# A decoder trunk's gates: the low-rank product from whole fp32 activations, in eight products a tile instead of sixteen

## The chip, the cores and the metric

The kernel runs on the 8 NeuronCores of one Trainium2 chip. Each core computes 128 of the 1024 rows of the output and the cores exchange nothing. The metric is the device time of the slowest core in microseconds (us). TensorE does the matrix products, VectorE, ScalarE and GpSimd the elementwise work, and SyncE (SP) issues nearly all transfers from HBM, in the order of its program.

## The reference

Two pre-RMSNorm residual layers on x of 1024 rows by 1024 features, each with a token mixer and a SwiGLU feed-forward layer, and a final RMSNorm. Layer 0's mixer is gated linear attention, and the change lies in its decay gates:

```
proj  = h @ w_in                        # q, k, v, g_out, and 16 columns a_lr
log_a = log_sigmoid(a_lr @ w_gate2 + b_gate) / 16
bcum  = cumsum(log_a)                   # inside a chunk
state = exp(sum log_a) * state + (k * exp(blast - bcum)).T @ v
```

`h` is the normalised x times a gain. `a_lr`, the low-rank product, is `h` (rows x 1024) by 16 columns of `w_in`; a second product with `w_gate2` (16 x 512) makes the gates of 512 key features. Layer 1's mixer is a chunked gMLP. All data are fp32.

## The kernel before

Each core owns one tile of 128 rows (tile 0) and needs the state that the up to seven tiles before it leave (tiles 1 to 7). It walks through all eight tiles for keys and gates, sums their decayed contributions, and then computes values, attention, the output projection, the feed-forward layer, the gMLP and the second feed-forward layer for its own tile alone. These later stages take their weights from one stream of units of 1 MB (`dram["w"]`, `load_unit`), twelve buffers deep; a buffer is loaded again when TensorE has used it.

Most products take operands of type fp32r, and nearly every fp32 operand is cut in two of these: ScalarE writes the high part (`high`, `xs_hi`, `a_hi`), VectorE subtracts it for the low part (`low`, `xs_lo`, `a_lo`), and `product` adds high by high, high by low and low by high, three products for one. A few small products run on plain fp32 operands instead, among them the level scores of the attention (L747, L749) and the heads' outputs (L785, L786).

For each tile i, features of the rows across partitions (`xt`) are loaded by `load_xt(i)` into one of two buffers `xt_raw`. The gain is multiplied in there, by VectorE for tiles 0 and 1 (semaphores `own_gained`, `x1_gained`, `xg_done`), by GpSimd (`gain_x`, L1686) for the others. ScalarE (L992) and VectorE (L1313) cut it into `xt_hi(i)` and `xt_lo(i)`. TensorE then runs `low_rank(i)` (L614): with the stationary operand `wa_parts` (16 high and 16 low columns of the weight, cut on the chip from `wa_stage`) it multiplies the high and the low part of the tile, for each of the 8 groups of 128 features, into 32 rows of PSUM. It raises `al_ready`. ScalarE and VectorE cut the result into `al_parts`, `gate(i)` (L646) multiplies with the gate weights, and log-sigmoid, its sums over rows (`decay_sums`, `carry`, L660), the exponential (`decay`, L1052) and the scaled keys follow on ScalarE and VectorE. `keys(i)` multiplies the same `xt` parts with the key weights, `state_sum` the scaled keys with the rows x.

The order on every engine is written out by hand; an engine waits in its program's order, and so does SP's queue. SP's program begins with the gains and the first halves of `xt` of tile 0 and the key weights, `load_xt(1)`, `wa`, the gate weights `wg`, then `load_xt(2)`, the rows of tile 1 (`load_x(1)`), the gate bias, the rows of tile 0, and the query weights (units 0 and 1, in halves). TensorE begins with products of zeros (L695), tile 0's keys, `low_rank(0)`, `low_rank(1)`, `keys(1)`, `gate(1)`, `low_rank(2)`, half of `keys(2)`, `gate(0)`, the rest of `keys(2)`, and the query panel.

Of the kernel before, what the change touches and what calls it, by code (L numbers as in the profile page):

```python
# [21 lines left out]
FR = mybir.dt.float32r  # L22
U8 = mybir.dt.uint8
ALU = mybir.AluOpType
# [3 lines left out]
P = 128  # L28
# [3 lines left out]
KT = D // P  # L32
# [140 lines left out]
def build_program(nc, names):  # L173
# [3 lines left out]
    with ExitStack() as top:  # L177
        def sem(name):
            return top.enter_context(nc.semaphore(name))

        def place(name, at, shape, dt=F32):
            return nc.alloc_sbuf_tensor_at(name, shape, dt, offset=at)
# [75 lines left out]
        bcum = place("bcum", G_AT + 60 * KB, [P, BANK])  # L258
        g_nat = place("g_nat", G_AT + 62 * KB, [P, D])
        masks = place("masks", G_AT + 66 * KB, [P, len(LEVELS) + 1, P], U8)  # L260
        wa_stage = place("wa_stage", G_AT + 67 * KB, [P, KT, RANK])
        wa_parts = place("wa_parts", G_AT + 67 * KB + 512, [P, KT, 2 * RANK], FR)
        al_parts = place("al_parts", G_AT + 68 * KB + 512, [6 * RANK, P], FR)
        square_junk = place("square_junk", G_AT + 52 * KB, [P, D])
        o_junk = place("o_junk", G_AT + 48 * KB, [P, HEADS, DV])
# [35 lines left out]
        xt_ld = [sem(f"xt_ld_{s}") for s in range(2)]  # L301
        x_ld = [sem(f"x_ld_{s}") for s in range(2)]
        x_half_ld = [sem(f"x_half_ld_{s}") for s in range(4)]
        consts_set, tri_cut, wa_hi_done, wa_lo_done, wg_hi_done, wg_lo_done = (
            sem(n) for n in ("consts_set", "tri_cut", "wa_hi_done", "wa_lo_done", "wg_hi_done", "wg_lo_done"))
        xg_done, xt_hi_done, xt_lo_done, squared, ms_done, rstd_done = (
            sem(n) for n in ("xg_done", "xt_hi_done", "xt_lo_done", "squared", "ms_done", "rstd_done"))
        al_ready, al_hi_done, al_lo_done, k_ready, k_kept, z_ready, z_done, z_abs, z_exp, z_ln = (
# [37 lines left out]
        def f32(ap):  # L346
            return ap.bitcast(F32)
# [27 lines left out]
        def xt_hi(i):  # L375
            return a_hi[:, :, :] if i == 0 else xs_hi[:, i % 2, :, :]

        def xt_lo(i):
            return a_lo[:, :, :] if i == 0 else xs_lo[:, i % 2, :, :]
# [21 lines left out]
        def key_bank(i):  # L401

            return (3, 4, 1)[i] if i < 3 else 4

        def low_rank_at(i):

            return ps[0:2 * RANK, 5 if i else 2, 0:P]
# [4 lines left out]
        def w_hi(u):  # L412
            return high[u % HI_SLOTS][:, :]
# [4 lines left out]
        def panel(ap, width):  # L418
            return ap.rearrange("p (k c) -> p k c", c=width)
# [5 lines left out]
        def turn_of(i):  # L425

            return {0: 1, 1: 0}.get(i, i)
# [33 lines left out]
        def product(pe, out, s_hi, s_lo, m_hi, m_lo, first, last):  # L461
            pe.matmul(out, s_hi, m_hi, start=first, stop=False)  # L462
            pe.matmul(out, s_hi, m_lo, start=False, stop=False)  # L463
            return pe.matmul(out, s_lo, m_hi, start=False, stop=last)  # L464
# [31 lines left out]
        def _(sp):  # L496
            def load_unit(u):
                if st.before[u] is not None:
                    sp.wait_ge(unit_used, st.before[u] + 1)
                elif st.slot[u] == RAW_SLOTS - 1:  # L500

                    sp.wait_ge(xt_lo_done, TILES)
                elif st.slot[u] >= GLA_SLOTS:

                    sp.wait_ge(u_summed, TILES - 1 + min(2 * (st.slot[u] - GLA_SLOTS + 1), TILES - 1))
                sp.dma_start(w_raw(u), dram["w"][u]).then_inc(w_ld[st.slot[u]], 16)

            def load_xt(i):

                if i >= 2:  # L510
                    sp.wait_ge(xt_lo_done, i - 1)
                sp.dma_start(xt_raw[:, i % 2, :, :], dram["xt"][i]).then_inc(xt_ld[i % 2], 16)

            def load_x(i):
# [18 lines left out]
            for i in range(2):  # L533
                load_unit_half(EARLY_ORDER[1], i)
            load_xt(1)
            sp.dma_start(wa_stage[:, :, :], dram["wa"]).then_inc(wa_ld, 16)
            sp.dma_start(wg_stage[:, :], dram["wg"]).then_inc(wg_ld, 16)
            load_xt(2)
            load_x(1)
# [50 lines left out]
        def _(pe):  # L590
# [23 lines left out]
            def low_rank(i):  # L614
                if i >= 2:
                    pe.wait_ge(al_lo_done, turn_of(i - 1) + 1)
                for kt in range(KT):
                    if i == 1:
                        pe.wait_ge(x1_lo if kt < KT // 2 else xt_lo_done, 1 if kt < KT // 2 else 2)
                    pe.matmul(low_rank_at(i), wa_parts[:, kt, :], xt_hi(i)[:, kt, :], start=kt == 0, stop=False)  # L620
                    mm = pe.matmul(low_rank_at(i), wa_parts[:, kt, :], xt_lo(i)[:, kt, :], start=False,
                                   stop=kt == KT - 1)
                mm.then_inc(al_ready, 1)

            def keys(i, tiles=range(KT)):
                if i >= 3:
                    pe.wait_ge(k_kept, i)
                for kt in tiles:
                    u = st.units["a", "k", 0][kt // 4]
                    if i == 0:  # L630
                        wait_early_unit(u, kt % 4)
                        if kt == 0:
                            pe.wait_ge(own_lo, 1)
                        if kt == 4:
                            pe.wait_ge(xt_lo_done, 1)
                    mm = product(pe, ps[:, key_bank(i), :], xt_hi(i)[:, kt, :], xt_lo(i)[:, kt, :], panel(w_hi(u), BANK)[:, kt % 4, :],
                                 panel(w_lo(u), BANK)[:, kt % 4, :], kt == 0, kt == KT - 1)
                    if i == TILES - 1 and kt % 4 == 3:
                        mm.then_inc(unit_used, 1)
                if i < TILES - 1 and tiles[-1] == KT - 1:  # L640
                    mm.then_inc(k_ready, 1)
# [53 lines left out]
                mm = pe.matmul(ps[:, 7, :], zeros[:, 0:P], zeros[:, :], start=True, stop=True)  # L695
            mm.then_inc(warmed, 1)
            keys(0)
            pe.wait_ge(wa_lo_done, 1)
            low_rank(0)
            low_rank(1)  # L700
            keys(1)
            pe.wait_ge(wg_lo_done, 1)
            gate(1)
            pe.wait_ge(xt_lo_done, 3)
            low_rank(2)
            keys(2, range(KT // 2))
            gate(0)
            keys(2, range(KT // 2, KT))
# [1 line left out]
            gate(2)  # L710
            decay_sums(1)
            for i in range(3, TILES):
                pe.wait_ge(xt_lo_done, i + 1)
                low_rank(i)
                if i == 3:
                    keys(i, range(KT // 2))
                    carry(1)
                    own_turned()
                    keys(i, range(KT // 2, KT))
                else:  # L720
                    keys(i)
                    carry(i - 2)
                decay_sums(i - 1)
                gate(i)
                if i == 3:
                    pe.wait_ge(qk_kept, 2)
                    pe.wait_ge(cum_kept, 1)
                state_sum(i - 2, 0)
# [249 lines left out]
        def _(act):  # L978
# [81 lines left out]
                cut_hi_half(act, EARLY_ORDER[0], i)  # L1060
            for i in range(2):
                cut_hi_half(act, EARLY_ORDER[1], i)
            act.wait_ge(wa_ld, 16)
            nc.scalar.activation(wa_parts[:, :, 0:RANK], wa_stage[:, :, :], ACT.Copy).then_inc(wa_hi_done, 1)
            for i in range(2):
                act.wait_ge(xg_done if i else x1_gained, 1)
                nc.scalar.activation(xt_hi(1)[:, features_half(i), :], xt_raw[:, 1, features_half(i), :], ACT.Copy
# [242 lines left out]
        def _(dve):  # L1310
# [71 lines left out]
            cut_lo_half(dve, EARLY_ORDER[0], 1)  # L1382
            for i in range(2):
                cut_lo_half(dve, EARLY_ORDER[1], i)
            dve.wait_ge(wa_hi_done, 1)
            nc.vector.tensor_tensor(wa_parts[:, :, RANK:], wa_stage[:, :, :], f32(wa_parts[:, :, 0:RANK]), ALU.subtract
                                    ).then_inc(wa_lo_done, 1)
            dve.wait_ge(xt_ld[1], 16)
            for i in range(2):
                nc.vector.tensor_tensor(xt_raw[:, 1, features_half(i), :], xt_raw[:, 1, features_half(i), :],  # L1390
# [456 lines left out]
```

## Time and profile before

| What | Value |
|---|---|
| median of 3 runs (lowest to highest) | 496.74 us (495.03 to 496.81) |
| the profiled execution | 497.44 us, of which the span of the slowest core's instructions is 495.7 us |
| spans of the 8 cores | 491.7 to 495.7 us |
| TensorE (PE) busy | 480.0 us, 97% of the span |
| VectorE (DVE) busy | 402.6 us, 81% |
| ScalarE (ACT) busy | 351.8 us, 71% |
| moved from and to HBM | 136.92 MB, 276 GB/s over the span |
| mean granted TensorE clock, slowest core | 0.996 of full speed |

The profile is of one execution, on its slowest core (core 7). PE is a matmul, PEld the load of its stationary operand, which overlaps it; SPq is SP's queue of transfers. Lines such as L620 are those of the listing. Matmuls are pipelined, so the time from one start to the next, not the duration that a row shows, is what one costs in a run of them. "Idle before" is how long the engine had waited, with what ended the wait.

### The profile page before, as it was taken

What the parts mean: (1) busy time and instruction counts of PE and PEld (TensorE: products, weight loads), DVE (VectorE), ACT (ScalarE), POOL (GpSimd) and SP (SyncE); (2) the same over time, 40 slices, a digit from 0 to 9 for tenths busy, and PEclk for the clock granted to TensorE, in tenths of its full rate; (3) what the DMA queues carried; (4) which work ended last, traced back from release to release, by engine and by line L of the source; (5) the groups of instructions that cost most, each with busy time, mean ns of one, the idle gap of its engine ahead of it and who ended that gap; (6) DMA issues with size and microseconds to landing.
All of it is one profiled execution on the core that took longest, in us unless ns stands there. A gap on an engine that the chain in (4) does not pass through costs nothing.

```text
span 495.7 us, 6167 instructions; the slowest of 8 cores (491.7 to 495.7 us)
## 1 busy us (share of the span) xinstructions
PE 480.0 (97%) x2335; PEld 391.7 (79%) x2335; DVE 402.6 (81%) x384; ACT 351.8 (71%) x393; POOL 58.3 (12%) x60
## 2 busy tenths in 40 slices
PE   8887999999999999999999999999999999999995
PEld 3665788888889977888889878887888778888893
DVE  3557778675588479999979799998999899998783
ACT  3456779754853569877778599886778499777751
POOL 0114222212510015001002020200000020000000
PEclk9999999999999999999999999999999999999998
DMA  7892554646895399999999999999999999999911
GB/s 205 232 295 91 208 225 163 218 129 247 238 322 184 124 307 306 334 343 350 341 337 337 327 342 338 345 340 331 344 338 334 336 342 346 339 338 332 333 65 44
DMA packets 22734, 136.92 MB, mean 276 GB/s; under 512 B 2704, under 2 KB 3216, under 8 KB 8112
## 3 DMA queue, kind: packets, MB, share of 16 engines
q1 hardware_dynamic: 22432, 135.76, 81.7%
q0 software_dynamic: 272, 0.75, 0.5%
q8 instruction: 19, 0.31, 0.2%
q14 instruction: 11, 0.09, 0.1%
HBM read 135.98 MB, written 0.52 MB: 275 GB/s over the span
## 4 chain that ended last, share of the span: by engine, by line
PE 56%; issue 21%; DVE 11%; ACT 5%; DMA 4%; POOL 1%; SPq 1%; POOLq 0%; ACTq 0%; DVEq 0%
PE ps L462 17%; PE ps L464 17%; PE ps L463 16%; DVE low L442 5%; DMA raw<-w 3%; ACT high L437 2%; DMA xt_raw<-xt 2%; PE ps L747 1%; DVE low L455 1%; DVE a_lo L1530 1%; PE ps L792 1%; PE ps L905 1%; POOL nrstd L1729 1%; DVE vt L1569 0%; PE ps L873 0%
## 5 line engine op out<-in xcount | busy, mean ns | idle before, releaser
L442 DVE TENSOR_TENSOR low<-raw,high 128x2048 fp32r<-128x2048 f32 x113 | 257.9, 2319 | 4.4 <-ACT high L437 4.3
L437 ACT ACTIVATE high<-raw 128x2048 fp32r<-128x2048 f32 x114 | 215.7, 1916 | 23.1 <-PE ps L464 13.4
L462 PE MATMUL ps<-high,a_hi 128*128 128x512 f32 (+1 forms) x352 | 137.6, 391 | 3.4 <-DVE low L455 3.0
L464 PE MATMUL ps<-high,a_lo 128*128 128x512 f32 (+1 forms) x352 | 134.2, 381 | 0.0
L463 PE MATMUL ps<-low,a_hi 128*128 128x512 f32 (+1 forms) x352 | 133.8, 380 | 0.0
L462 PEld LDWEIGHTS ps<-high,a_hi 128*128 128x128 f32 x352 | 66.2, 188 | 19.4 <-DVE low L455 4.8
L464 PEld LDWEIGHTS ps<-high,a_lo 128*128 128x128 f32 x352 | 66.2, 188 | 13.2
L463 PEld LDWEIGHTS ps<-low,a_hi 128*128 128x128 f32 x352 | 66.3, 188 | 12.1 <-issue 0.2
L462 PE MATMUL ps<-high,ht_hi 128*128 128x512 f32 x136 | 54.6, 402 | 0.5 <-DVE low L442 0.5
L464 PE MATMUL ps<-high,ht_lo 128*128 128x512 f32 x136 | 53.7, 395 | 0.0
L463 PE MATMUL ps<-low,ht_hi 128*128 128x512 f32 x136 | 53.6, 394 | 0.0
L462 PEld LDWEIGHTS ps<-high,ht_hi 128*128 128x128 f32 x136 | 25.6, 188 | 6.7 <-DVE low L442 1.0
L1729 POOL TENSOR_TENSOR nrstd<-nms,minus_half 128x1 f32<-128x1 f32 x4 | 8.2, 2052 | 192.2 <-DVE nms L1547 192.2
L464 PEld LDWEIGHTS ps<-high,ht_lo 128*128 128x128 f32 x136 | 25.6, 188 | 6.0
L463 PEld LDWEIGHTS ps<-low,ht_hi 128*128 128x128 f32 x136 | 25.6, 189 | 5.5
L462 PE MATMUL ps<-high,xs_hi 128*128 128x512 f32 x56 | 22.5, 402 | 0.0
L462 PE MATMUL ps<-kd,xa_hi 128*128 128x512 f32 x56 | 22.2, 397 | 0.0
L464 PE MATMUL ps<-high,xs_lo 128*128 128x512 f32 x56 | 22.1, 395 | 0.0
L463 PE MATMUL ps<-low,xs_hi 128*128 128x512 f32 x56 | 22.1, 394 | 0.0
L464 PE MATMUL ps<-kd,xa_lo 128*128 128x512 f32 x56 | 21.9, 391 | 0.0
L1191 ACT ACTIVATE a_hi<-ps,cols 128x128 fp32r<-128x128 f32 x32 | 9.1, 368 | 17.8 <-PE ps L792 17.8
L463 PE MATMUL ps<-kd,xa_hi 128*128 128x512 f32 x56 | 21.8, 389 | 0.0
(188 smaller groups left out, 620.5 us busy)
## 6 DMA issues: line engine op xcount, KB each, us to landing
raw<-w SPq DMA_DIRECT2D x114, 1024.0 KB, 17.6
raw<-w SPq DMA_DIRECT2D x8, 512.0 KB, 13.1
xt_raw<-xt SPq DMA_DIRECT2D x7, 512.0 KB, 9.3
xr<-x SPq DMA_DIRECT2D x7, 512.0 KB, 4.7
xr<-x SPq DMA_DIRECT2D x7, 256.0 KB, 5.4
xt_raw<-xt SPq DMA_DIRECT2D x2, 256.0 KB, 6.4
h<-x SPq DMA_DIRECT2D x1, 512.0 KB, 12.6
mask_stage<-level_masks SPq DMA_DIRECT2D x1, 512.0 KB, 5.7
```

Source lines behind the costliest of these rows:

```text
L437: nc.scalar.activation(w_hi(u), w_raw(u), ACT.Copy).then_inc(hi_done, 1)
L442: nc.vector.tensor_tensor(w_lo(u), w_raw(u), f32(w_hi(u)), ALU.subtract).then_inc(lo_done, 1)
L455: nc.vector.tensor_tensor(w_lo(u)[:, unit_half(i)], w_raw(u)[:, unit_half(i)], f32(w_hi(u)[:, unit_half(i)]), ALU.subtract).then_inc(lo_do ...
L462: pe.matmul(out, s_hi, m_hi, start=first, stop=False)
L463: pe.matmul(out, s_hi, m_lo, start=False, stop=False)
L464: return pe.matmul(out, s_lo, m_hi, start=False, stop=last)
L747: mm = pe.matmul(level_scores(n)[:, hd, :, :], z, level(z, b)[:, :, 1, :], start=True, stop=True)
L792: mm = pe.transpose(turned_at(kt), source[:, tile(kt)], ident[:, :])
L905: mm = pe.transpose(ps[:, 6, tile(k)], source[:, tile(k)], ident[:, :])
L1191: nc.scalar.activation(a_hi[:, kt, :], turned_at(kt), ACT.Copy, scale=column(GAIN[n] + kt)).then_inc(a_hi_done, 1)
L1530: nc.vector.scalar_tensor_tensor(out=a_lo[:, kt, :], in0=turned_at(kt), scalar=column(GAIN[n] + kt), in1=f32(a_hi[:, kt, :]), op0=ALU.mult ...
L1729: nc.gpsimd.tensor_tensor(nrstd[:, n - 1:n], nms[:, n - 1:n], minus_half[:, 0:1], ALU.pow).then_inc(n_rstd, 1)
```

## The change

The low-rank product reads the scaled tile `xt_raw` itself, uncut, in plain fp32, and the weight `wa_wide` in plain fp32, 16 columns and 16 columns of zeros, padded on the host. So a tile takes 8 products, and the weight is not cut on the chip. Since TensorE now reads `xt_raw`, the transfer that refills its buffer waits for `al_ready` too, and so does the unit whose buffer lies over it. The products wait for the scaling (`own_gained`, `x1_gained`, `xg_done`) and no longer for the cuts; the waits for the cuts stand ahead of the keys. `low_rank(2)` and those of tiles 3 to 7 stand ahead of these waits.

```diff
-        wa_stage = place("wa_stage", G_AT + 67 * KB, [P, KT, RANK])
-        wa_parts = place("wa_parts", G_AT + 67 * KB + 512, [P, KT, 2 * RANK], FR)
+        wa_wide = place("wa_wide", G_AT + 67 * KB + 512, [P, KT, 2 * RANK])
...
 def load_unit(u):
                     sp.wait_ge(xt_lo_done, TILES)
+                    sp.wait_ge(al_ready, TILES)
...
 def load_xt(i):
                 if i >= 2:
                     sp.wait_ge(xt_lo_done, i - 1)
+                    sp.wait_ge(al_ready, i - 1)
                 sp.dma_start(xt_raw[:, i % 2, :, :], dram["xt"][i]).then_inc(xt_ld[i % 2], 16)
...
-            sp.dma_start(wa_stage[:, :, :], dram["wa"]).then_inc(wa_ld, 16)
+            sp.dma_start(wa_wide[:, :, :], dram["wa"]).then_inc(wa_ld, 16)
...
 def low_rank(i):
                 if i >= 2:
                     pe.wait_ge(al_lo_done, turn_of(i - 1) + 1)
+                if i >= 2:
+                    pe.wait_ge(xg_done, i)
                 for kt in range(KT):
+                    if i == 0:
+                        pe.wait_ge(own_gained, 1 + kt // (KT // 2))
                     if i == 1:
-                        pe.wait_ge(x1_lo if kt < KT // 2 else xt_lo_done, 1 if kt < KT // 2 else 2)
-                    pe.matmul(low_rank_at(i), wa_parts[:, kt, :], xt_hi(i)[:, kt, :], start=kt == 0, stop=False)
-                    mm = pe.matmul(low_rank_at(i), wa_parts[:, kt, :], xt_lo(i)[:, kt, :], start=False,
+                        pe.wait_ge(x1_gained if kt < KT // 2 else xg_done, 1)
+                    mm = pe.matmul(low_rank_at(i), wa_wide[:, kt, :], xt_raw[:, i % 2, kt, :], start=kt == 0,
                                    stop=kt == KT - 1)
                 mm.then_inc(al_ready, 1)
...
 def keys(i, tiles=range(KT)):
+                    if i == 1:
+                        pe.wait_ge(x1_lo if kt < KT // 2 else xt_lo_done, 1 if kt < KT // 2 else 2)
...
             keys(0)
-            pe.wait_ge(wa_lo_done, 1)
+            pe.wait_ge(wa_ld, 16)
             low_rank(0)
...
             gate(1)
+            low_rank(2)
             pe.wait_ge(xt_lo_done, 3)
-            low_rank(2)
...
             for i in range(3, TILES):
+                low_rank(i)
                 pe.wait_ge(xt_lo_done, i + 1)
-                low_rank(i)
...
-            act.wait_ge(wa_ld, 16)
-            nc.scalar.activation(wa_parts[:, :, 0:RANK], wa_stage[:, :, :], ACT.Copy).then_inc(wa_hi_done, 1)
...
-            dve.wait_ge(wa_hi_done, 1)
-            nc.vector.tensor_tensor(wa_parts[:, :, RANK:], wa_stage[:, :, :], f32(wa_parts[:, :, 0:RANK]), ALU.subtract
-                                    ).then_inc(wa_lo_done, 1)
...
-        "wa": np.ascontiguousarray(i["a_w_in"][0][:, oa:oa + RANK].reshape(KT, P, RANK).transpose(1, 0, 2)),
+        "wa": np.pad(i["a_w_in"][0][:, oa:oa + RANK].reshape(KT, P, RANK).transpose(1, 0, 2), ((0, 0), (0, 0), (0, RANK))),
```

## Rows read from the trace of the kernel before

**Rows 1.** The page, busy us of each engine with its share of the span.

```profile
PE 480.0 (97%) x2335; PEld 391.7 (79%) x2335; DVE 402.6 (81%) x384; ACT 351.8 (71%) x393; POOL 58.3 (12%) x60
```

**Rows 2.** Waits of TensorE: whole span (first), 51 to 490 us (others): total, times, longest.

```profile
PE ps L462 <- DVE low L455: 3.0, 3, 1.5
...
PE ps L660 <- ACT eb L1052: 1.6, 1, 1.6
PE ps L462 <- DVE low L442: 0.9, 3, 0.5
```

**Rows 3.** Timeline of TensorE before 51 us: start, us, what, idle before.

```profile
1.46 10.75 PE L695 MATMUL ps<-zeros 128*128 128x512 f32 x18 [1.46 <-DVE zeros L1374]
...
19.52 0.22 PE L620 MATMUL ps<-a_hi,wa_parts 128*32 128x128 f32 x1
...
32.86 0.48 PE L646 MATMUL ps<-wg_parts,al_parts 96*128 96x512 f32 x1 [1.49 <-DVE zb L1335]
...
50.55 0.50 PE L660 MATMUL ps<-la_hi,causal_r 128*128 128x512 f32 x1 [1.60 <-ACT eb L1052]
```

**Rows 4.** The chain that ended last, 14 to 51 us: start, us, what.

```profile
14.55 14.72 DMA raw<-w
29.30 1.07 ACT high L450
...
50.01 0.50 ACT eb L1052
```

**Rows 5.** Timeline of SP's queue: start of the issue, its us, what is issued.

```profile
6.28 0.60 SPq L537 DMA_DIRECT2D wg_stage<-wg  x1
12.15 0.34 SPq L512 DMA_DIRECT2D xt_raw<-xt  x1
...
14.55 3.57 SPq L525 DMA_DIRECT2D raw<-w  x4
...
58.91 0.43 SPq L512 DMA_DIRECT2D xt_raw<-xt  x1
```

**Rows 6.** Instructions on the tile wa_parts: ns min/median/max, start us.

```profile
L1064 ACT ACTIVATE wa_parts<-wa_stage x1: 309/309/309, 17.7 to 17.7; 128x128 fp32r<-128x128 f32 x1
```

**Rows 7.** Timeline of TensorE, tile 4's first and last of 16 records, and what follows.

```profile
59.10 0.22 PE L620 MATMUL ps<-xs_hi,wa_parts 128*32 128x128 f32 x1
...
60.00 0.22 PE L621 MATMUL ps<-xs_lo,wa_parts 128*32 128x128 f32 x1
60.06 0.44 PE L462 MATMUL ps<-high,xs_hi 128*128 128x512 f32 x1
```

**Rows 8.** Plain fp32 products: TensorE's timeline (two rows), the chain (last row).

```profile
155.24 1.05 PE L749 MATMUL ps<-q_t,k_t 128*128 128x128 f32 x8
156.05 0.47 PE L462 MATMUL ps<-high,a_hi 128*128 128x512 f32 x1
...
161.77 0.43 PE ps L785 x2
```

**Rows 9.** Transfers issued at 6.28, 48.24 and 58.91 us: the last number is us to landing.

```profile
wg_stage<-wg SPq DMA_DIRECT2D x1, 192.0 KB, 12.7
xr<-x SPq DMA_DIRECT2D x1, 512.0 KB, 5.0
xt_raw<-xt SPq DMA_DIRECT2D x1, 512.0 KB, 7.1
```

**Rows 10.** Busy time by stretch: after POOL come granted clock, DMA share, GB/s.

```profile
27.00:30.00 3.00, 3.00 (x26) 2.55 (x25) 0.00 (x0) 0.70 (x1) 0.00 (x0) 1.00 1.00 345
200.00:300.00 100.00, 100.00 (x476) 82.85 (x475) 92.32 (x62) 78.88 (x70) 8.65 (x3) 1.00 1.00 338
490.00:493.00 3.00, 0.00 (x0) 0.00 (x0) 1.75 (x5) 1.44 (x3) 0.55 (x1) 0.79 0.00 0
```

**Rows 11.** Timelines of ScalarE and GpSimd, tile 6's first cut and its scaling.

```profile
73.08 1.06 ACT L992 ACTIVATE xs_hi<-xt_raw 128x1024 fp32r<-128x1024 f32 x1
...
67.44 1.89 POOL L1686 TENSOR_TENSOR xt_raw<-xt_raw,cols 128x1024 f32<-128x1024 f32 x1
```

More of the change, by code:

```diff
@@ L303, in build_program @@
         x_half_ld = [sem(f"x_half_ld_{s}") for s in range(4)]
-        consts_set, tri_cut, wa_hi_done, wa_lo_done, wg_hi_done, wg_lo_done = (
-            sem(n) for n in ("consts_set", "tri_cut", "wa_hi_done", "wa_lo_done", "wg_hi_done", "wg_lo_done"))
+        consts_set, tri_cut, wg_hi_done, wg_lo_done = (
+            sem(n) for n in ("consts_set", "tri_cut", "wg_hi_done", "wg_lo_done"))
         xg_done, xt_hi_done, xt_lo_done, squared, ms_done, rstd_done = (
```

## The prediction

> **What bounds the kernel now.** I read the page's busy times first, then the waits of TensorE, then its timeline over the gates' stage, then the chain that ended last, SP's timeline, and the landings of single transfers. TensorE is busy for 97% of the span [rows 1], so the question is where its 3% of idle lies. In the stretch from 51 to 490 us the two largest groups of waits are one of 1.6 us, which is the wait that ends at 50.55 us and is only counted there, and one of 0.9 us in three pieces [rows 2]; so behind 50.55 us TensorE stands idle for about 1 us in 440. So there are two regimes. From 50.55 us on TensorE's own work sets the end, and a microsecond of work added to it there is a microsecond of time. Before 50.55 us it does not: TensorE has gaps such as the 1.49 us ahead of tile 0's gate product and the 1.60 us ahead of the first carry [rows 3]. What ends last there is seen in the chain: a weight transfer (the first half of unit 0, the query weights) issued at 14.55 us lands at 29.3, ScalarE cuts it, and from there ScalarE and VectorE work in a row until the decay exponential at 50.01 us lets TensorE go at 50.55 [rows 4]. So before 50.55 us the end is set by when that transfer lands, 21.3 us ahead of the carry.
>
> The issue order on SP decides that landing. SP starts `xt` of tile 2 only at 12.15 us, because it waits there for the second cut of tile 0; behind it in the same queue stand the rows of tile 1, the gate bias, the rows of tile 0 and then the query weights at 14.55 [rows 5].
>
> **The change, part by part.**
>
> *Removed.* ScalarE's cut of `wa` takes 0.31 us at 17.7 us [rows 6], and VectorE's subtraction of the same tile goes with it. Both engines are done with that stretch before the query weights land at 29.3 us [rows 4], so I count nothing; if that cover were gone the gain could be 0.3 us, as their tile 1 work behind it would start that much earlier. The doubled `wa` transfer (64 KB more) delays what follows it in the queue by 0.3 us at the 229 GB/s worked out below. The queue behind it will be empty before the next issue, so this too counts nothing.
>
> *The products themselves.* Now a tile takes 16 records of 128 columns, from 59.10 to 60.06 us: 0.96 us [rows 7], 0.06 each. After, a tile has 8 products of plain fp32 operands. The trace has such products: four of 128x128 by 128 columns stand as 8 records and take 155.24 to 156.05, 0.101 us a record; one of 256 columns is two records and takes 0.43, so 0.215 a record and 0.108 for 128 columns [rows 8]. So an fp32 product is two records, each at half the pace of the present ones, and 8 products are again 16 records: 16 x 0.101 = 1.62 us to 16 x 0.108 = 1.72 us. No row has a 32-column stationary operand in plain fp32; below, the cost is bounded by the present 0.06 a product if the narrow operand made it a single pass (8 x 0.06 = 0.48 us), above by 1.72. I take 1.72, because the two fp32 rows, of 128 and 256 columns, agree on the pace per column to 7%: +0.76 us a tile.
>
> Tiles 4 to 7 lie behind 50.55 us, where TensorE has no idle time: 4 x 0.76 = +3.0 us. Tiles 0 to 3 lie before it. Tile 3's 0.76 goes into the 1.60 us wait at 50.55; tiles 0 to 2 add 2.3 us ahead of the wait for tile 0's gate product, which the next item makes longer by more than that. If that cover were gone they would cost 2.3 - 1.5 = 0.8 us there.
>
> *The added waits on SP.* The transfer of tile i's `xt` now also waits until TensorE has finished the low-rank product of tile i-2, as that product reads the raw buffer. For tile 2 this is the product of tile 0, which starts at 19.52 us [rows 3], behind tile 0's keys, whose weights' landing is untouched. It ends at 19.52 + 1.72 = 21.24, with 0.2 us until its last result is out: SP goes on at 21.45, not 12.15. Everything behind it in the queue goes with it, 9.3 us later: tile 1's rows, the gate bias, tile 0's rows, the query weights.
>
> What of the 9.3 us reaches the path? Today the queue is full: the gate weights, issued at 6.28 us, land 12.7 later at 18.98 [rows 5, 9], and from there to 29.27 the five transfers of 0.52, 0.52, 0.26, 0.52 and 0.52 MB (2.36 MB) take 10.3 us, 229 GB/s. After the change the queue runs dry at about 19 us and restarts with a 0.5 MB transfer, which alone takes 5.0 us from issue to landing [rows 9]: 26.45 us. The other 1.84 MB at 229 GB/s take 8.0 us: landing at 34.45, +5.2 us. The bound below is the pace of the stretch 27 to 30 us, 345 GB/s [rows 10]: 5.3 us, landing at 31.75, +2.5. I take +5.2, since the same transfers in the same order ran at 229. All that follows (cut, gate, decay) is a row of ScalarE and VectorE work behind that landing, so the carry moves from 50.55 to about 55.7 us.
>
> The Trainium skill ("DMA: Bandwidth & Descriptors", Specifications) puts the limit of one core at about 358 GB/s of HBM. By that, an estimate, the landing would be near 31.6 us and the sum 3 us less than mine; the rows just named decide for me.
>
> *The later waits on SP* (tiles 3 to 7, and unit 14 behind tile 7). Queued behind each are the next rows of x and one weight unit, all of which wait today for VectorE's cuts of x anyway. The tightest I checked is tile 6: issued at 58.91 today [rows 5], it would wait for tile 4's product, 59.10 + 5.2 + 1.72 + 0.2 = 66.2; landing 7.1 later [rows 9], 73.3. GpSimd's scaling, at 67.44 today, would have run at 72.6, so it is 0.7 us late and done at 75.2; ScalarE's cut at 73.08 today would come at 78.3 [rows 11]. Hidden by 3 us; without that slack, 0.7.
>
> *The waits on the scaled activations on TensorE* are not new time: the cuts that it waits for today come after the scaling. For tile 2 the scaled tile is there at 26.45 + 1.9 = 28.3, about when TensorE reaches it.
>
> **Sum.** +5.2 (the landing) + 3.0 (tiles 4 to 7) = +8.2 us, from 497.4 (the profiled execution, 495.7 of span and 1.7 around it) to 505.6. That execution is 0.7 us above the median of the runs, 496.74, so I expect 504.9, 1.6% more. A change of under 0.5% (2.5 us) can hardly be told from none here.
>
> **The rivals.**
>
> *The queue catches up.* The restarted queue runs at 345 GB/s, since nothing else is in flight: +2.5 + 3.0, 502.2. For it: that pace is reached at 27 to 30 us. Against it: the same transfers took 10.3 us with a full queue. Chance 0.15.
>
> *The product is not four times as dear.* If 32 stationary columns made each fp32 product one record of 0.06, tiles 4 to 7 would gain 4 x 0.48 = 1.9 us instead of losing 3.0. With +5.2 from the landing: 500.0. Against it: the number of records followed the type, not the shape, in both fp32 rows. Chance 0.06.
>
> *The clock falls.* TensorE will wait for tile 0's gate product from about 33.5 to 38.0 us. In the trace, the stretch 490 to 493 us, with TensorE idle, has a mean granted clock of 0.79 [rows 10]: it fell from 2.4 to 1.2 GHz after the last product. At the start of the kernel 18 records of 512 columns, 18 x 0.43 = 7.7 us at the pace of [rows 8], took 10.75 [rows 3], so coming from idle costs about 3 us. Behind 38 us the gaps that remain before the carry (1.60 - 0.76 = 0.8, and 1.5 of the 3.0 us of waits for cut weights, whose longest, 1.5, lies earlier [rows 2]) would take 2.3 of the 3; if they take nothing, +3.0: 507.9. It decides once those gaps are used up. The Trainium skill ("TensorE: Matmul & The Clock Gate", "Why this matters for your kernels") warns of idle gaps between bursts of products for this reason. Chance 0.09.
>
> *The weight stream takes it all back: no change.* From 200 to 300 us the DMA engines are busy for 1.00 of the time, at 338 GB/s [rows 10]. If the stream, and not TensorE, set the pace there, a stage in front of it that is 8 us longer would only let the stream run ahead, and the time would stay at 496.7. It decides if the later weight issues don't move with TensorE. Against it: TensorE waits for a cut weight for 0.9 us in all behind 51 us [rows 2], and its records fill the stretch; so at most 0.9 of the 8.2 us can be taken back. Chance 0.08, of which 0.02 for a gain of over 0.5%, through the removed cuts and waits.
>
> **How the numbers follow.** My own case, both terms within their bounds, has 0.62, and gives 503.5 to 506.5. The first three rivals are slower too: 0.62 + 0.15 + 0.06 + 0.09 = 0.92 slower, 0.06 within 0.5%, 0.02 faster. The range goes from the landing's and the product's lower bounds taken together (+2.5 + 4 x 0.66 = +5.1, so 501.8, less 0.8 for the spread of the runs) to the clock's case: 501.0 to 508.0.
>
> **What would show it.** In the new profile: SP's issue of `xt` of tile 2 near 21.4 us, not 12.15; a hole in the DMA share between 19 and 24 us; the query weights' landing between 31.7 and 34.5 us; TensorE's wait for tile 0's gate product three times as long; the carry near 55.7 us; 16 records a tile at 0.107 us, and each tile from 4 on 0.76 us longer; behind the last tile, every stage shifted by one and the same 8 us. I am wrong if the landing does not move, if a tile's products stay under 1.2 us, or if the shift shrinks between 100 us and the end.

## The result and the profile after

The change makes the kernel slower: 506.74 us as the median against 496.77 for the kernel before on the same chip, ratio 1.0208 with a 95% interval of 1.0175 to 1.024. The profiled execution took 507.06 us, its slowest core (core 2) a span of 505.3; before it was 497.44 and 495.7. The forecast was 504.9 in a range of 501.0 to 508.0, so +8.2 us was expected in the profiled execution and +9.6 came. One run of each kernel, 3 to 4% longer than its others, is not in the ratio.

I read the new profile in the order of the rows of before. First the page's busy times, which answer to [rows 1]:

```profile
PE 489.0 (97%) x2335; PEld 398.6 (79%) x2335; DVE 400.2 (79%) x383; ACT 352.3 (70%) x392; POOL 56.8 (11%) x60
```

TensorE is still busy for 97% and has as many records as before, 2335: eight fp32 products leave sixteen records. Its busy time grew by 9.0 us, but that is no measure of the cost of the product, as records are longer behind a wait (0.50 us for 0.39) and at the halved clock (0.63 us). Next TensorE's waits over the whole span (total, times, longest), which answer to [rows 2]:

```profile
PE ps L652 <- DVE zb L1339: 4.7, 1, 4.7
PE ps L461 <- DVE low L454: 2.1, 1, 2.1
...
PE ps L461 <- DVE low L441: 1.0, 3, 0.5
PE ps L666 <- ACT eb L1058: 0.6, 1, 0.6
```

The wait for tile 0's gate is now 4.7 us, where [rows 3] had 1.49, and the wait at the first carry fell from 1.6 to 0.6 us. Where these lie is seen in TensorE's timeline (start, us, what, idle before), against [rows 3, 7]:

```profile
19.78 3.68 PE L625 MATMUL ps<-xt_raw,wa_wide 128*32 128x128 f32 x32
...
39.00 0.77 PE L652 MATMUL ps<-wg_parts,al_parts 96*128 96x512 f32 x1 [4.65 <-DVE zb L1339]
...
56.00 0.50 PE L666 MATMUL ps<-la_hi,causal_r 128*128 128x512 f32 x1 [0.55 <-ACT eb L1058]
...
64.32 0.39 PE L463 MATMUL ps<-kd,xa_lo 128*128 128x512 f32 x1
64.64 1.93 PE L625 MATMUL ps<-xt_raw,wa_wide 128*32 128x128 f32 x16
66.50 0.50 PE L461 MATMUL ps<-high,xs_hi 128*128 128x512 f32 x1
66.84 0.39 PE L462 MATMUL ps<-low,xs_hi 128*128 128x512 f32 x1
...
76.17 1.93 PE L625 MATMUL ps<-xt_raw,wa_wide 128*32 128x128 f32 x16
```

The carry moved from 50.55 to 56.00 us, by 5.45. A tile's product now goes from 64.64 to 66.50, 1.86 us in place of 0.96, and the tiles stand 11.53 us apart (64.64 to 76.17); before, their first low-rank products stood 10.46 apart (59.10, 69.56, 80.02, 90.48). The chain that ended last (start, us, what) and SP's timeline show where the first shift is from, against [rows 4] and [rows 5]:

```profile
24.01 11.41 DMA raw<-w
35.44 1.06 ACT high L449
...
55.46 0.49 ACT eb L1058
```

```profile
6.13 0.70 SPq L538 DMA_DIRECT2D wg_stage<-wg  x1
21.81 0.34 SPq L513 DMA_DIRECT2D xt_raw<-xt  x1
...
24.01 2.47 SPq L526 DMA_DIRECT2D raw<-w  x4
...
66.65 0.33 SPq L513 DMA_DIRECT2D xt_raw<-xt  x1
```

SP issues tile 2's activations at 21.81 us, not 12.15, and the query weights at 24.01, not 14.55. They land 11.41 us later and ScalarE cuts them from 35.44 on, in place of 29.30. The stretches of the same core (busy time of PE, PEld, DVE, ACT and POOL, then granted clock, DMA share, GB/s) answer to [rows 10]:

```profile
18.00:21.00 3.00, 2.80 (x17) 2.27 (x18) 2.87 (x6) 1.75 (x3) 0.00 (x0) 1.00 0.00 0
21.00:24.00 3.00, 3.00 (x26) 2.72 (x25) 0.45 (x1) 0.47 (x2) 0.00 (x0) 1.00 0.21 22
24.00:27.00 3.00, 3.00 (x15) 2.40 (x14) 0.28 (x1) 0.06 (x1) 0.61 (x1) 1.00 1.03 339
27.00:30.00 3.00, 3.00 (x17) 2.27 (x16) 0.59 (x1) 1.31 (x2) 1.28 (x1) 1.00 0.86 96
...
36.00:39.00 3.00, 0.00 (x1) 0.03 (x1) 2.37 (x4) 1.97 (x4) 0.00 (x0) 0.66 1.06 313
39.00:42.00 3.00, 3.00 (x7) 2.42 (x8) 2.43 (x4) 2.36 (x5) 0.00 (x0) 0.50 0.90 286
```

There is the hole: no byte from 18 to 21 us and 22 GB/s up to 24. After the longer wait the granted clock fell to 0.50, which is 1.2 of 2.4 GHz.

The profile holds one execution of each core, so I took four marks on all eight cores: ScalarE's first cut of the query weights (the landing), the first carry, the first product of the stage behind the gates (`zz`), and the end. In the kernel after, that cut waits for the transfer in every core; in the kernel before, in three of the sixteen cores, it starts 0.6 to 1.0 us after the transfer has landed, right behind ScalarE's earlier work, as in five cores of the runs below with a third buffer. Mean over the cores, least and greatest in brackets, us:

| kernel | landing | carry | carry to `zz` | `zz` to the end |
|---|---|---|---|---|
| before | 27.0 (24.8 to 29.3) | 47.9 (45.8 to 50.6) | 76.2 | 369.4 (368.8 to 371.1) |
| before, on another chip | 26.3 (23.9 to 27.5) | 47.1 (45.0 to 48.1) | 76.2 | 369.5 (368.8 to 371.8) |
| after | 32.6 (30.3 to 35.4) | 53.3 (50.8 to 56.0) | 80.5 | 368.9 (368.8 to 369.1) |
| after, on another chip | 32.6 (31.1 to 35.3) | 53.4 (51.6 to 55.9) | 80.5 | 369.3 (368.8 to 371.0) |

So the whole change lies in two terms, the carry (+5.5 and +6.3 in the two pairs) and the stretch from the carry to `zz` (+4.3, within 0.1 us in every core). Behind `zz` nothing is given back and nothing is added.

### The profile page after: what moved, and what is told of

Its sections match the earlier page's. It is cut to its first block, busy times and chain, and to the rows that moved or that the text cites. A ratio compares the mean times of both kernels' runs of the same rounds, so it can differ in the third digit from the quotient of the medians.

```text
span 505.3 us, 6177 instructions; the slowest of 8 cores (500.1 to 505.3 us)
## 1 busy us (share of the span) xinstructions
PE 489.0 (97%) x2335; PEld 398.6 (79%) x2335; DVE 400.2 (79%) x383; ACT 352.3 (70%) x392; POOL 56.8 (11%) x60
## 4 chain that ended last, share of the span: by engine, by line
PE 48%; issue 22%; DVE 17%; ACT 6%; DMA 5%; SPq 1%; POOL 1%; POOLq 0%; ACTq 0%; DVEq 0%
PE ps L461 14%; PE ps L463 14%; PE ps L462 13%; DVE low L441 10%; DMA raw<-w 5%; ACT high L436 2%; PE ps L625 2%; PE ps L753 1%; DVE low L454 1%; DVE vt L1567 1%; DVE vt L1570 1%; DVE vstat L1560 1%; DVE a_lo L1531 1%; ACT high L449 1%; PE ps L798 1%
## 5 line engine op out<-in xcount | busy, mean ns | idle before, releaser
L461 PEld LDWEIGHTS ps<-high,a_hi 128*128 128x128 f32 x352 | 66.2, 188 | 17.8 <-DVE low L454 3.1
L463 PEld LDWEIGHTS ps<-high,a_lo 128*128 128x128 f32 x352 | 66.2, 188 | 13.2
L461 PE MATMUL ps<-high,xs_hi 128*128 128x512 f32 x56 | 23.7, 424 | 0.0
```

## The experiments

The theory: the carry is late because tile 2's activations wait on SP for tile 0's product, and the query weights wait behind them; the second term is the fp32 products of tiles 4 to 7, 0.76 us each for the pace of their records and some 0.3 us each that I had not priced. Rivals: the clock's fall costs something; the landing does not depend on the place in the queue; the 0.3 us comes from the changed place of TensorE's waits and not from the product. Six of the kernels (the first four below and the last two) ran on a chip that granted a mean clock of only 0.84 to 0.86 from 200 us to 490 us, where the kernel before took 529 us, so each ratio is against the kernel before on the same chip, and the marks up to `zz` are compared.

**A buffer of its own for tile 2.** The change whole, but tile 2's activations go to a third buffer, so that SP does not wait for them (all that read them take them from there):

```diff
+        xt_two = place("xt_two", X_AT + 24 * KB, [P, KT, P])
...
+        def xt_of(i):
+            return xt_two[:, :, :] if i == 2 else xt_raw[:, i % 2, :, :]
...
-                if i >= 2:
+                if i >= 3:
                     sp.wait_ge(xt_lo_done, i - 1)
                     sp.wait_ge(al_ready, i - 1)
-                sp.dma_start(xt_raw[:, i % 2, :, :], dram["xt"][i]).then_inc(xt_ld[i % 2], 16)
+                sp.dma_start(xt_of(i), dram["xt"][i]).then_inc(xt_two_ld if i == 2 else xt_ld[i % 2], 16)
...
```

> The changed kernel with a third buffer for the activations of tile 2, so that their transfer waits for nothing and the queue behind it is issued at once; the fp32 products stay. Theory (two separate terms: 5.5 us from the late landing of the query weights, and about 1.07 us for each of tiles 4 to 7 from the products): the landing is back near 29 us, the first carry near 50.6 us, the period of tiles 4 to 7 still 11.5 us; total 496.8 + 4.3 = 501.1 us. Rival A (the products alone make the delay, the landing only uses up idle time): carry stays near 56 us, total about 506. Rival B (the landing alone): the tile period falls back to 10.5 us, total about 497.

Measured: 532.94 against 529.08 us, ratio 1.0085 [1.0046, 1.0125]. SP's timeline of its slowest core:

```profile
7.73 0.54 SPq L518 DMA_DIRECT2D xt_two<-xt  x1
...
9.99 3.46 SPq L531 DMA_DIRECT2D raw<-w  x4
```

The query weights are issued at 9.99 us, the landing is at 26.9 (24.5 to 28.3), and the carry at 48.0 (47.2 to 48.8), which is where the kernel before has it, although this chip granted core 2 a clock of only 0.81 from 39 to 48 us. The period of tiles 4 to 7 stays at 11.53. So the carry's term goes with the wait alone, and the +0.85% that stays (4.5 us of 529) is the other term.

**The waits alone.** The kernel before, with nothing of the change but SP's added waits:

```diff
                     sp.wait_ge(xt_lo_done, TILES)
+                    sp.wait_ge(al_ready, TILES)
...
                 if i >= 2:
                     sp.wait_ge(xt_lo_done, i - 1)
+                    sp.wait_ge(al_ready, i - 1)
```

> The kernel before, with its sixteen fp32r products, and only the two added waits of SP for the low-rank product. Theory: SP issues the activations of tile 2 near 20.8 us instead of 12.2, 1 us earlier than in the changed kernel because tile 0's products are 0.9 us shorter; the query weights land near 34.3 us, the first carry near 55.0 us, the tile period is 10.46 us as before; total 496.8 + 4.4 = 501.2 us, and with the first experiment the parts sum to the whole. Rival A (a late landing only uses up idle time): total 496.8. Rival C (the clock's fall in the longer wait costs time of its own): more than 501.2 by up to 1.9 us.

Measured: 534.55, ratio 1.0097 [1.0065, 1.0128]. SP's timeline and then the chain in the slowest core:

```profile
19.57 0.34 SPq L514 DMA_DIRECT2D xt_raw<-xt  x1
...
22.23 3.65 SPq L527 DMA_DIRECT2D raw<-w  x4
```

```profile
22.23 10.05 DMA raw<-w
...
32.30 1.07 ACT high L450
```

The cores' landing is at 31.8 (30.3 to 33.9) and the carry at 52.6 (50.9 to 55.5), 4.7 us later than in the kernel before, with the old products. The two terms, +0.97% here and +0.85% in the run above, add up to 1.8%; the change has 2.08%, and the intervals allow it. The later waits, for tiles 3 to 7, cost nothing here: six cores have the 76.2 us from the carry to `zz` that the kernel before has. Cores 6 and 7 have 78.8, without a wait of TensorE in that stretch: this chip granted core 6 a mean clock of 0.82 from 65 to 70 us and again from 110 to 120, where core 3 had 1.00.

**Products of 128 columns.** The change whole, but with a stationary operand of 128 columns; the 96 columns beside the 32 hold the weights of the next products, and nobody reads their rows of the result:

```diff
-        wa_wide = place("wa_wide", G_AT + 67 * KB + 512, [P, KT, 2 * RANK])
+        wa_wide = place("wa_wide", G_AT + 67 * KB, [P, (KT + 3) * 2 * RANK])
...
+        def low_rank_out(i):
+            return ps[:, 5 if i else 2, 0:P]
...
-                    mm = pe.matmul(low_rank_at(i), wa_wide[:, kt, :], xt_raw[:, i % 2, kt, :], start=kt == 0,
+                    mm = pe.matmul(low_rank_out(i), wa_wide[:, kt * 2 * RANK:kt * 2 * RANK + P], xt_raw[:, i % 2, kt, :], start=kt == 0,
...
```

> The changed kernel with a stationary operand of 128 columns (the 32 wanted and 96 more, whose output rows nobody reads) instead of 32. In the changed kernel a tile costs 1.86 us for 16 records (0.109 for each further record) plus about 0.1 us more at entry and at exit than before. Theory D (the narrow plain-fp32 stationary operand is not loaded ahead of the running product, and that is the unforeseen 0.3 us a tile): entry and exit fall to 0.23 and 0.31 us, a tile's low-rank part to about 1.75 us, the tile period to 11.2 us, total 506.7 - 1.3 = 505.4. Theory E (the type's switch or the order of the waits is the cause): the same entry as with 32 columns, total unchanged at 506.7. Theory F (the load of the stationary operand sets the pace): records slower than 0.109 us, total above 507.

Measured: 536.92, ratio 1.0153 [1.0117, 1.0188]. How the product is entered stands in the timeline of weight loads. First the kernel before and the kernel after at tile 4, then this run:

```profile
58.66 0.19 PEld L464 LDWEIGHTS ps<-kd,xa_lo 128*128 128x128 f32 x1
58.88 0.11 PEld L620 LDWEIGHTS ps<-xs_hi,wa_parts 128*32 128x32 f32 x1
```

```profile
64.10 0.19 PEld L463 LDWEIGHTS ps<-kd,xa_lo 128*128 128x128 f32 x1
64.64 1.67 PEld L625 LDWEIGHTS ps<-xt_raw,wa_wide 128*32 128x32 f32 x16 [0.35 <-issue]
66.50 0.19 PEld L461 LDWEIGHTS ps<-high,xs_hi 128*128 128x128 f32 x1 [0.20 <-issue]
```

```profile
62.43 0.19 PEld L466 LDWEIGHTS ps<-kd,xa_lo 128*128 128x128 f32 x1
62.66 1.99 PEld L628 LDWEIGHTS ps<-xt_raw,wa_wide 128*128 128x128 f32 x16
64.56 0.19 PEld L464 LDWEIGHTS ps<-high,xs_hi 128*128 128x128 f32 x1
```

Before, the first load of the product starts at 58.88, with the last value product, and the product follows 0.22 us later [rows 7]. After, the load starts at 64.64, only with its own product, 0.32 us after the last value product began at 64.32. With 128 columns it again starts with the last value product (62.66), and the product follows at 62.89. The period of tiles 4 to 7 falls from 11.53 to 11.26 us, 0.27 a tile. So fp32 alone does not do it, and 32 columns alone do not (the kernel before has them): the two together do. (The wider operand also fills 128 rows of the result instead of 32; these runs do not part the two.) The Trainium skill ("TensorE: Matmul & The Clock Gate", "Step-by-step: what each phase is for") says that TensorE pulls a weight load ahead of products in flight if it goes to other rows or to the background buffer. The first and the third of these traces show a load pulled ahead, the second does not, and no run here shows which of the two conditions it missed.

**Products in the gap.** The change whole, with 14 products whose result nobody reads ahead of tile 0's gate product, to keep TensorE from idling there:

```diff
             keys(2, range(KT // 2))
+            u = st.units["a", "k", 0][0]
+            for n in range(14):
+                pe.matmul(ps[:, 7, :], xt_hi(2)[:, 0, :], panel(w_hi(u), BANK)[:, 0, :], start=True, stop=True)
             gate(0)
```

> The changed kernel with 14 further products (about 3.3 us, into a bank that is written afresh later) in TensorE's wait of 4.65 us for tile 0's gate product, where the granted clock fell to 1.2 GHz and ten products after it took 0.43 us instead of 0.23. Theory: the clock does not fall, but the time is unchanged at 506.7 us and the carry stays at 56.0, since the 1.9 us are taken by TensorE's later wait for the carry. Rival C (the fall costs time): total lower by up to 1.9 us, 504.8.

Measured: 538.72, ratio 1.0168 [1.0133, 1.0204]. TensorE's timeline, then the stretches from 36 us:

```profile
34.30 3.44 PE L715 MATMUL ps<-high,xs_hi 128*128 128x512 f32 x14
39.36 0.47 PE L652 MATMUL ps<-wg_parts,al_parts 96*128 96x512 f32 x1 [1.62 <-DVE zb L1342]
...
46.60 0.50 PE L461 MATMUL ps<-high,a_hi 128*128 128x512 f32 x1 [1.22 <-DVE low L454]
```

```profile
36.00:39.00 3.00, 1.74 (x8) 1.07 (x6) 2.04 (x3) 2.34 (x4) 0.00 (x0) 1.00 0.96 341
39.00:42.00 3.00, 2.64 (x11) 2.18 (x12) 2.73 (x4) 2.00 (x3) 0.00 (x0) 1.00 1.01 363
```

The clock stays at 1.00 through the stretches where the kernel after had 0.66 and 0.50. In this slowest core the carry follows the landing by 20.58 us; in the kernel after, with the clock down, by 20.56; over the eight cores it is 20.6 to 21.4 and 20.6 to 21.3. So the fall of the clock costs nothing: ScalarE and VectorE set the carry, and what TensorE loses goes into waits that it has when the clock stays up, such as the 1.22 us for a cut weight at 46.60. The slowest core of the kernel after has no wait between tile 0's gate product and the carry.

**The buffer without the change.** The kernel before with the third buffer of the first run (the same lines):

> The kernel before, with its sixteen fp32r products, and a third buffer for the activations of tile 2, so that SP waits for nothing ahead of the query weights. Theory (the landing of the query weights sets the first 50 us): as in the first experiment the landing is near 26.8 us instead of 29.3, the first carry near 48.0 instead of 50.6 us; with the tile period unchanged at 10.46 us the total is 2.0 to 2.5 us below the kernel before, a ratio of 0.995 to 0.996. Rival A (the queue is full in the kernel before, so an earlier issue lands no earlier): carry at 50.6 us, ratio 1.000.

Measured: ratio 1.0001 [0.9983, 1.002]. In its slowest core the query weights are issued at 8.12 us, 6.4 earlier than in [rows 5], and ScalarE cuts them at 28.08:

```profile
8.12 19.94 DMA raw<-w
28.08 1.07 ACT high L455
```

Over the cores the landing is 26.0 us, against 26.3 and 27.0 without the buffer. The theory on record for this run (0.995 to 0.996) fell, and rival A held: the queue is full before the change, so an earlier issue only waits longer in it (19.94 us from issue to landing, where [rows 4] had 14.72). The added wait costs because it lets the queue run empty, not because 9 us of issue time are worth 9 us.

**Both mends.** The change with the third buffer and the 128 columns:

> The changed kernel with both mends: a third buffer for tile 2, and the stationary operand of 128 columns. Theory: the gains add up. Carry near 48.6 us, tile period 11.26 us, 3.2 us more than before for tiles 4 to 7 and 2.0 less from the landing: 1 to 2 us above the kernel before, a ratio of 1.002 to 1.006, and 1.1 us below the changed kernel with the third buffer alone. Rival: the fp32 products cost more than they show in the tile period, ratio 1.008 as with the third buffer alone.

Measured: 499.64, ratio 1.0077 [1.0056, 1.0097], where 1.002 to 1.006 was expected: the 2 us counted off there for an earlier landing did not come, as in the run above. Landing 26.4, carry 47.8, carry to `zz` 79.4 in every core: 3.2 us over the kernel before, which is 4 x 0.80 (the carry is 0.7 us over the 47.1 of the kernel before on the same chip). What is left is the pace of the fp32 records, the term as forecast.

**Both kernels again.** The kernel before and the kernel after as they are, beside the run above:

> The kernel before, unchanged, for its trace on the same chip as these experiments. Both theories: its first carry is within 0.5 us of 50.6 us and its tile period 10.46 us, as the chips differ only in later stages, where their granted clocks differ.

> The changed kernel, unchanged, for its ratio and trace on the same chip as these experiments. Theory: the two parts measured apart, 0.9% and 1.0%, add up to a ratio of 1.018 to 1.021; first carry near 56 us, tile period 11.53 us. Rival: the parts overlap, ratio 1.010 to 1.013.

Measured: 497.26 us for the kernel before, in a single run, and 508.16 for the kernel after, ratio 1.0225 [1.0196, 1.0254]. Their marks are in the table above. The core that ends last is another one each time: it is that with the latest landing (core 7 and core 2 first, core 1 after the change here), or one where TensorE waits once for 2.3 us for the low part of cut activations (`ht_lo`; core 2 of the kernel before here, 371.8 from `zz` to the end).

**Query weights first.** The kernel before, where SP issues the first half of the query weights ahead of the gate bias, the second half ahead of tile 0's rows, and tile 3's activations right behind these:

```diff
             load_x(1)
+            load_unit_half(EARLY_ORDER[2], 0)
             sp.dma_start(gate_bias[:, :], dram["gate_bias"].partition_broadcast(P)).then_inc(gate_ld, 16)
+            load_unit_half(EARLY_ORDER[2], 1)
             load_x(0)
-            for u in EARLY_ORDER[2:]:
-                for i in range(2):
-                    load_unit_half(u, i)
+            load_xt(3)
+            for i in range(2):
+                load_unit_half(EARLY_ORDER[3], i)
...
-            load_xt(3)
```

> The kernel before with its first loads in another order on SP: the first half of unit 0's query weights (sixteen transfers' worth of work that the first gate waits for) is issued right behind the activations of tile 2, ahead of the gate bias, tile 0's residual rows and the activations of tile 3. Nothing is left out. Theory (the landing of those weights sets the first 50 us in the kernel before as well, and the carry follows it by about 21 us in every core): the landing comes some 2 to 3 us earlier than the mean of 27 us over the cores before, the carry 2 to 2.5 us earlier, and with it the end: ratio 0.995 to 0.997. Rival (the transfers that are pushed back, the gate bias and tile 3's activations, land that much later and their readers take it back, or the landing is set by the queue's total and does not move): ratio 0.999 to 1.001 with the carry at 47 to 48 us as before.

Measured: 494.49 against 497.07, ratio 0.9959 [0.994, 0.9979]. This beats both kernels. SP's timeline, the chain and ScalarE's timeline in the slowest core:

```profile
11.49 0.34 SPq L512 DMA_DIRECT2D xt_raw<-xt  x1
...
12.35 0.67 SPq L525 DMA_DIRECT2D raw<-w  x1
13.06 0.68 SPq L541 DMA_DIRECT2D gate_bias<-gate_bias  x1
```

```profile
45.34 0.50 ACT eb L1053
45.88 0.50 PE ps L661
```

```profile
24.55 0.19 ACT L1001 ACTIVATION_READ_ACCUMULATOR square_junk<-xr 128x1 f32 x1
24.64 1.04 ACT L450 ACTIVATE high<-raw 128x1024 fp32r<-128x1024 f32 x1
```

ScalarE's first cut is at 24.4 us (23.4 to 25.0), the carry at 45.6 (44.7 to 46.0), and from there on the marks are those of the kernel before (76.2 and 369.1). The cut no longer shows the landing: the transfer lands at 21.2 to 24.1 us, and in all eight cores ScalarE starts the cut without a wait, right behind its earlier work. So the landing sets the first 50 us in the kernel before too, up to the point where ScalarE's own work does, and in a full queue what helps is a place ahead of other bytes.

**TensorE's waits in their old place.** The change whole, with the waits for the low parts ahead of the low-rank product, as in the kernel before:

```diff
+            pe.wait_ge(xt_lo_done, 3)
             low_rank(2)
-            pe.wait_ge(xt_lo_done, 3)
...
-                low_rank(i)
                 pe.wait_ge(xt_lo_done, i + 1)
+                low_rank(i)
```

> The kernel after, with TensorE's waits of a tile for the cut of the low parts put ahead of the low-rank product again, as they stand in the kernel before; nothing is left out. Theory (the 0.3 us a tile beside the products are there because the load of the 32-column fp32 operand doesn't run ahead): the period of tiles 4 to 7 stays at 11.5 us, the first load of a tile's product still starts with its first product, some 0.3 us behind the tile's last value product, and the ratio is 1.019 to 1.024 as for the kernel after. Rival (the changed place of the waits cost it): the period falls to 11.3 us or below, and the ratio falls by 0.002 or more against the kernel after.

Measured: 506.37 and 507.27 us against 497.07 for the kernel before, too few for an interval. The period is 11.53 us, carry to `zz` 80.5, and the load still starts with its product:

```profile
63.97 1.67 PEld L625 LDWEIGHTS ps<-xt_raw,wa_wide 128*32 128x32 f32 x16 [0.36 <-issue]
```

The rival is out: the 0.3 us belongs to the product.

**Weights ahead of the wait.** The change whole, without a buffer more, with SP's issues of the query weights and of both tiles' rows moved ahead of the wait for tile 2, and then the same with 128 columns:

```diff
-            load_xt(2)
             load_x(1)
+            load_unit_half(EARLY_ORDER[2], 0)
             sp.dma_start(gate_bias[:, :], dram["gate_bias"].partition_broadcast(P)).then_inc(gate_ld, 16)
+            load_unit_half(EARLY_ORDER[2], 1)
             load_x(0)
-            for u in EARLY_ORDER[2:]:
+            load_xt(2)
+            for u in EARLY_ORDER[3:]:
```

> The kernel after with its first loads in another order on SP, and no buffer more: both halves of unit 0's query weights, tile 1's residual rows, the gate bias and tile 0's residual rows are issued ahead of the activations of tile 2, whose issue has to wait for the products of tile 0 (21.8 us in the kernel after). Nothing is left out. Theory (the landing term is there because the weights stand behind that wait on the queue, and the rest is the products): the landing of the first half falls to 23 to 26 us in every core, the carry to 45 to 48 us, the period of tiles 4 to 7 stays at 11.53 us, and the time is that of before plus 4.3 less the 2 that the same order gave the kernel before: ratio 1.003 to 1.007. Rival (tile 2's activations, now alone behind the wait, become what the first gate's stretch waits for): the carry stays above 50 us, ratio 1.012 or more.

> As the run before it, with the stationary operand of the low-rank product 128 columns wide (the columns past the 32 hold the weights of the products that follow, their rows of the result are read by nobody). Theory: landing and carry as in the run before it, the period of tiles 4 to 7 at 11.26 us, ratio lower by some 0.002: 1.001 to 1.005, so that the change with both mends is about the kernel before and still above the kernel before with its own query weights first (0.9959). Rival (the two mends share a cost): no lower than the run before it.

Measured: 537.29, ratio 1.0141 [1.0099, 1.0183], and 537.63, ratio 1.0155 [1.012, 1.0191]. My theory of these two runs fell, and the rival on record for the first held. The chain and the waits of TensorE in the slowest core of the first:

```profile
21.17 9.18 DMA xt_raw<-xt
30.51 1.90 POOL xt_raw L1689
```

```profile
PE ps L627 <- POOL xt_raw L1689: 3.7, 1, 3.7
```

In the first run the query weights land at 20.2 to 23.2 us, no later than the theory had them, but the carry does not follow. Now the activations of tile 2 are the late transfer: issued at 21.17 us into a queue that is still full of what went ahead of them, they land 9.2 us later, where in the kernel after they took 4.4. TensorE and ScalarE wait for their scaling, and the carry is at 53.0 and 53.8 us, no earlier than without the new order. The 128 columns again bring the period to 11.26, but at a carry 0.9 us later and with overlapping intervals the two runs' times do not tell it. The wait for the buffer has to go; moving it behind something else only changes what is late.

## Why the prediction was right, and where it missed

*The bound.* Two regimes, as forecast. What TensorE does behind the carry adds to the end in full: the shift is 9.74 us at `zz` (126.70 to 136.44) and 9.6 at the end.

*The landing.* Forecast: SP goes on at 21.45, the transfer of tile 2 is there at 26.45, the query weights at 34.45, the carry at 55.7. Measured in the slowest core: 21.81, 26.39 (the start of GpSimd's scaling), 35.4 and 56.00. The pace of the full queue, 229 GB/s, was the better one to take for the restart, and the lower bound (345 GB/s) the worse: the 1.84 MB behind tile 2 took 9.0 us in this core, about 204 GB/s, and the stretch from 27 to 30 us moved only 96 GB/s at a share of 0.86. The term is right in its mechanism, +5.5 for +5.2 at the carry, and in part by luck in its size: the landing itself moved by 6.1 us in the slowest cores (29.30 to 35.44), of which 0.7 did not reach the carry, because in the core of before ScalarE also waited 0.55 us for tile 3's scaled activations (at 40.81 us), and in that of after it did not. In the second pair the mean carry moved by 6.3. The Trainium skill ("DMA: Bandwidth & Descriptors", Specifications) with its limit of about 358 GB/s gave, as an estimate, a landing near 31.6 us; two of the eight cores (30.3 us both) came in under it, six did not.

*The products: the step that missed.* The prediction has 16 x 0.108 = 1.72 us a tile, +0.76, "because the two fp32 rows, of 128 and 256 columns, agree on the pace per column". The pace is right: 32 records of tiles 0 and 1 run from 19.78 to 23.39 us and 16 of tile 4 take 1.86, so 16 more cost 1.75, 0.109 each. What was mis-sized is the tile's term. It measures 11.53 - 10.46 = 1.07 us, so four tiles cost 4.3 and not 3.0. The sum took the records alone and no price for entering and leaving them, where a narrow fp32 operand is loaded only when its product starts; the 128 columns give 0.27 of the missing 0.31 back.

*What was hidden.* The wait at the first carry fell by 1.05 us, from 1.60 to 0.55, which is tile 3's longer product; the forecast hid it there. The removed cuts show nowhere. The later waits on SP are hidden: tile 6's transfer is issued at 66.65 (66.2 forecast), scaled from 72.43 on and cut at 78.72 (78.3 forecast), and between the carry and 110 us TensorE has no wait in any core of the two profiles of the kernel after.

*The rivals.* The clock did fall to 1.2 GHz in the gap, as that rival had it, but its price is nothing, not 3 us, as waits ahead of the carry took up all that TensorE lost: with the clock kept up the carry keeps its distance from the landing. The queue caught up in the best cores only (landing 30.3 us), not in the one that ends last. The product is not a single pass. The stream of weights took nothing back: 369.0 us from `zz` to the end before, 368.9 after. Together: 5.45 + 4.29 - 0.14 = 9.6 us in the slowest cores, of which 8.2 were forecast, and the products hold 1.3 of the 1.4 us that were missing.

## What to carry to other kernels

Price a wait that is added to an issue queue by whether it lets the queue run empty: in the full queue here an earlier issue brought nothing and a better order 0.4%, and behind the added wait the landing moved by 6.1 of its 9.7 us. When a group of products changes type or width, price entering and leaving the group as well as its records, above all the first weight load, and look in the load timeline for whether it starts before its own product. A gap on an engine costs only what the chain that ends it does not already cover, and here that held for the clock lost in it.

## What the runs showed of the hardware beyond that

Here a plain fp32 stationary operand of 32 columns is not loaded while the product ahead of it runs (its first load starts at 64.64 us, with its own product), and the product behind the group is entered late too (0.20 us without a load at 66.50): 0.27 us a group, gone with 128 columns at the same number and pace of records (1.70 us for 16).

The same early transfer, the first half of the query weights, lands up to 5 us apart on the eight cores of one execution: at 23.8 to 29.3 us before and at 30.3 to 35.4 after. In three of the four profiles of the table, the core where it lands last ends last. In the kernel after, the landing goes with the issue: the four cores where SP issues it at 21.0 to 21.6 us have it by 32.1, the four that issue it at 22.9 to 24.0 have it at 32.9 or later. In the kernel before, with the full queue, it does not: cores that issue it by 13.1 us have it at 25.8 to 27.8, the others, from 14.5 on, at 23.8 to 29.3. Why those differ is left open.
